# Cache copies queued behind the samples' value windows, and a router fed from unscaled rows in channel halves

## The diff under test

The samples' values windows are issued ahead of that turn's copies instead of behind them, and COPIES moves one copy from the first group to the router stage and one behind the first expert's down weights. PE computes row 2 of the next sample ahead of the fill-ins, and waits for the late values only before kind 2, DVE for the late keys only before the product that reads them. The identity and tile 1 of x are loaded on ACT's queue. In the router, the rows are turned unscaled; the row's scale multiplies the router's result on DVE, which also adds the bias (loaded on all partitions). For tile 1 the channels of w_xo come second half first, the turned rows and the router's product are made in halves of 64 partitions (channel index p*8+k), and its mean square comes from two half sums. ACT makes the scaled rows and tile 1's bf16 parts, POOL only the differences.

```diff
-        COPIES = [5, 1, 3, 1, 2, 2, 2, 2, 2, 2, 3, 2, 1, 3]
+        COPIES = [4, 1, 3, 1, 2, 2, 2, 2, 2, 2, 3, 2, 2, 2]
...
                 if b in ROUND_AT:
                     slim_round(ROUND_AT[b])
-                else:
-                    copy(COPIES.pop(0))
                 bb, use = place(("pv", b - 1))
                 sp.wait_ge(bank_full[bb], use + 1)
                 window(vwin, i["cache_v_win"], b, v_in)
+                if b not in ROUND_AT:
+                    copy(COPIES.pop(0))
...
+            load(act, "ident", ident[:, :], ident_rows)
+            load(act, "x1", x[:, 1, :], second_rows)
...
             for b in range(1, DEC_B):
-                row(b, 2)
+                if b == 1:
+                    row(b, 2)
...
                 values(b - 1)
+                if b + 1 < DEC_B:
+                    row(b + 1, 2)
...
-            norm_turned(0, P, 9), norm_turned(2, NS, 10)
-            residual("xo", 1, (0,))
+            residual("xo", 0)
+            scale_of(0, P, 9)
+            residual("xo", 2)
             gained("tr3", tb, gff, (0,))
+            scale_of(2, NS, 10)
+            residual("xo", 1, (1,))
+            dve.wait_ge(early_sum, 1)
...
             largest(0)
             gained("tr3", tb, gff, (2,))
-            residual("xo", 1, (1,))
             largest(2)
-            norm_turned(1, P, 11)
+            gained_half(1)
+            residual("xo", 1, (0,))
+            dve.wait_ge(squares, 11)
...
+            dve.sem_inc(scale_in, 1)
+            gained_half(0)
             slots(0)
-            gained("tr3", tb, gff, (1,))
+            tile_onehot(0, 0)
+            largest(1)
             slots(2)
...
-            largest(1), slots(1)
...
-            pair_onehot(0)
+            tile_onehot(0, 2)
+            slots(1)
+            tile_onehot(0, 1).then_inc(onehot_in, 2)
...
+            def turned_half(h):
+                src = x[:, 1, :].rearrange("n (p k) -> n k p", k=KC)
+                for kh in range(2):
+                    ps, s = take(pe, "tr3", 1, h, kh)
+                    for c in range(4):
+                        rows = src[:, 4 * kh + c, 64 * h:64 * h + 64]
+                        out = ps[64 * h:64 * h + 64, P * c:P * c + P]
+                        ins = M(out, rows, ident[:, :], start=True, stop=True) if h else TR(out, rows, ident[:, :])
+                    ins.then_inc(s, 1)
...
             rows_times("xo", 0, ta, P, 0)
             rows_times("xo", 2, ta, NS, SEQ)
+            read_out(pe, "xo", 0, 0), read_out(pe, "xo", 0, 1)
+            turned_rows(0)
+            tile1 = {1: take(pe, "xo", 1, 1)}
+            half_times(1, range(KC))
             pe.wait_ge(loaded["wr"], 16)
             route(0)
+            turned_rows(2)
+            half_times(0, range(KC // 2))
             route(2)
+            turned_half(1)
             position(0)
+            half_times(0, range(KC // 2, KC))
+            route_half(1)
             position(2)
+            turned_half(0)
+            route_half(0)
             position(1)
...
-                pe.wait_ge(xe_in, n + 2)
+                pe.wait_ge(xe_in, 1 if first and i == 0 else n + 2)
```

More of the change, by code:

```diff
@@ L219, in build @@
         gT = att[0:EXPERTS, 5336:5336 + T]
-        brow = att[0:1, 5632:5664]
+        brow = att[:, 5632:5664]
         cntf = att[0:1, 5664:5665]
@@ L295, in build @@
         for b in range(1, DEC_B):
-            add("qb", b, 2), add("pt", b - 1)
+            if b == 1:
+                add("qb", b, 2)
+            add("pt", b - 1)
             if b >= 2:
@@ L304, in build @@
             add("pv", b - 1)
+            if b + 1 < DEC_B:
+                add("qb", b + 1, 2)
             for f in FILL[b, 1]:
@@ L334, in build @@
             add("pvxt", g)
[L335 to L340, removed]
+        add("xo", 0, 0), add("xo", 0, 1), add("xo", 2), add("tr3", 0, 0), add("tr3", 0, 1), add("xo", 1, 1), add("route", 0)
+        add("tr3", 2, 0), add("tr3", 2, 1), add("xo", 1, 0), add("route", 2), add("tr3", 1, 1, 0), add("tr3", 1, 1, 1), add("pos", 0)
+        add("route", 1), add("pos", 2), add("tr3", 1, 0, 0), add("tr3", 1, 0, 1), add("pos", 1), add("count")
         number = {name: n for n, name in enumerate(jobs)}
@@ L441, in build @@
         hparts_in = sem("hparts_in")
+        scale_in = sem("scale_in")
+        rows_in = sem("rows_in")
+        early_sum = sem("early_sum")
+        early_root = sem("early_root")
+        bf_in = sem("bf_in")
+        left_in = sem("left_in")
         gt_full, gt_in = sem("gt_full"), sem("gt_in")
@@ L467, in build @@
         SLIM_LAST = [("mk", 1, 1), ("mv", 1, 1), ("out", 2), ("xq", 7), None]
+        ident_rows, second_rows = i["c_ident"], i["x_prompt"][0, P:2 * P, :]
         block = ctx.enter_context(nc.Block())
@@ L473, in _ @@
         def _(sp):
-            load(sp, "ident", ident[:, :], i["c_ident"])
-            for t in (0, 2, 1):
+            for t in (0, 2):
                 t0, n = TOK[t]
@@ L599, in _ @@
             load(sp, "bdn", bdn, i["b_down"][0])
-            load(sp, "brow", brow, i["b_router"])
+            load(sp, "brow", brow, bass.AP(i["b_router"].tensor, 0, [[0, P], [1, EXPERTS]]))
             load(sp, "expert", expert1, i["c_expert"])
@@ L713, in _ @@
             pool.wait_ge(bank_full[b_], use + 1)
-            pool.wait_ge(normed, 5)
+            pool.wait_ge(rows_in, 1)
             link(nc.gpsimd.tensor_copy(hparts[0][:, 0, :], hn[:, 0, :]))
@@ L729, in _ @@
             pool.wait_ge(hparts_in, 1)
[L730 to L740, removed]
+            for part in range(2):
+                for h in range(2):
+                    c = slice(512 * h, 512 * h + 512)
+                    pool.wait_ge(bf_in, 2 * part + h + 1)
+                    src = hn[:, 1, c] if part == 0 else rest[:, c]
+                    nc.gpsimd.tensor_tensor(rest[:, c], src, hparts[1][:, part, c], ALU.subtract).then_inc(left_in, 1)
+            pool.wait_ge(left_in, 4)
             pool.wait_ge(stored["kv"], 64)
@@ L956, in _, with scaled_rows @@
                 A(ta[:, :, SEQ + 16 * g:SEQ + 16 * g + 16], ps[:, 0:128].rearrange("p (c n) -> p c n", n=16), ACT.Copy).then_inc(s, 1)
[L958 to L967, removed]
+            def scaled_rows(t, n, ks):
+                return A(hn[0:n, t, :].rearrange("n (k p) -> n k p", p=P)[:, ks, :], x[0:n, t, :].rearrange("n (p k) -> n k p", k=KC)[:, ks, :],
+                         ACT.Copy, scale=stat[0:n, 16 + t:17 + t])
@@ new lines, in _ @@
+            read_out(act, "xo", 0, 0), read_out(act, "xo", 0, 1)
+            root(16, P, x[:, 0, :], hn[:, 0, :])
+            read_out(act, "xo", 2)
+            root(18, NS, x[0:NS, 2, :], hn[0:NS, 2, :])
+            act.wait_ge(scale_in, 1)
+            scaled_rows(0, P, slice(0, KC)).then_inc(rows_in, 1)
+            act.wait_ge(scale_in, 2)
+            scaled_rows(2, NS, slice(0, KC)).then_inc(rows_in, 1)
+            act.wait_ge(rows_in, 2)
+            for c in (1, 2):
+                ins = A(hn[NS * c:NS * c + NS, 2, :], hn[0:NS, 2, :], ACT.Copy)
@@ new lines, in _ @@
+            ins.then_inc(tall, 1)
+            read_out(act, "xo", 1, 1)
+            A(hn[:, 1, 512:D], x[:, 1, 512:D], ACT.Square, accum_out=meansq[:, 17:18]).then_inc(early_sum, 1)
+            read_out(act, "xo", 1, 0)
+            link(A(hn[:, 1, 0:512], x[:, 1, 0:512], ACT.Square, accum_out=meansq[:, 36:37]))
+            act.wait_ge(early_root, 1)
+            A(stat[:, 17:18], meansq[:, 36:37], ACT.Sqrt, bias=stat[:, 36:37], scale=1.0 / D).then_inc(squares, 1)
+            act.wait_ge(scale_in, 3)
@@ new lines, in _ @@
+            for h in range(2):
+                c = slice(512 * h, 512 * h + 512)
+                link(scaled_rows(1, P, slice(4 * h, 4 * h + 4)))
+                A(hparts[1][:, 0, c], hn[:, 1, c], ACT.Copy).then_inc(bf_in, 1)
+            for part in (1, 2):
+                for h in range(2):
+                    c = slice(512 * h, 512 * h + 512)
+                    act.wait_ge(left_in, 2 * (part - 1) + h + 1)
+                    A(hparts[1][:, part, c], rest[:, c], ACT.Copy).then_inc(bf_in, 1)
@@ L1034, in norm @@
                 V.tensor_scalar(dst, src, stat[0:n, col:col + 1], None, ALU.mult).then_inc(normed, 1)
-            def norm_turned(t, n, count):
-                norm(16 + t, n, x[0:n, t, :].rearrange("n (p k) -> n k p", k=KC), hn[0:n, t, :].rearrange("n (k p) -> n k p", p=P), count)
             def gained(name, dst, col, tiles=(0, 1, 2)):
@@ L1169, in row @@
                     V.tensor_tensor(pd[:, 0:2, :], pair, ps[:, :].unsqueeze(1).broadcast_to([P, 2, AW]), ALU.mult)
+                    if t == 0:
+                        dve.wait_ge(late_k, b + 1)
                     V.tensor_tensor(pd[:, 2, :], kw[:, 8, :], ps[:, :], ALU.mult).then_inc(s, 1)
@@ L1173, in row @@
                     V.tensor_tensor(pd[:, 1, :], far_first[:, t, :], ps[:, :], ALU.mult)
+                    if t == 0:
+                        dve.wait_ge(late_k, 1)
```

(122 more changed lines are left out.)

## What the kernel has to compute

```python
def _rmsnorm(x, g):
    return x * rsqrt(mean(x * x, -1) + RMS_EPS) * g

def reference(...):
    for xs in (prompt, samples):
        q, k, v, u = split(_rmsnorm(x, g_mix) @ w_in)
        # 8 heads: dilated windows (128,1), (512,4), (2048,16) over cache + new rows, T5 bias
        o_a = merge_branches(...)
        o_b = pool_mix(u)                       # trailing means over 2/4/8/16 rows
        x = x + concat(o_a, o_b) @ w_out
        x = x + cross_attn(_rmsnorm(x, g_x) @ w_xq, mem_k, mem_v) @ w_xo
        x = x + _moe(_rmsnorm(x, g_ff), ...)    # top 4 of 32
    y = _rmsnorm(x, g_final)
    k_win_sample = concat(cache_k_win, k)[:, 4:]    # and v alike

def _moe(h, w_router, b_router, w_gate_up, b_gate_up, w_down, b_down):
    logits = h @ w_router + b_router
    top_v, top_i = lax.top_k(logits, 4)
    gates = softmax(top_v)
    # for each expert, for its rows: clamped SwiGLU, (1024 x 2048) then (1024 x 1024), float32
```

## The kernel as it stood

| | |
|---|---|
| time, median of 3 runs (lowest to highest) | 1409.87 us (1401.8 to 1410.43) |
| profiled execution, time / span | 1409.75 us / 1408.0 us |
| PE, DVE, ACT, POOL busy, share of the span | 89%, 34%, 16%, 5% |
| chain that ended last, by engine | DMA 55%, PE 35%, DVE 5%, ACT 2% |
| of it, DMA wide<-in_w_gate_up | 49% |
| DMA packets, mean rate | 557.14 MB, 396 GB/s |
| granted TensorE clock | 0.968 |

### Its profile

How to read it: one execution, slowest core, us unless ns; L and a number is a source line. 1 busy time by engine, 2 the same in 40 slices (tenths; PEclk the granted TensorE clock), 3 DMA queues, 4 the chain that set the end, 5 groups by cost and what they waited for, 6 DMA issues and landing times.

```text
span 1408.0 us, 16530 instructions
## 1 busy us (share of the span) xinstructions
PE 1255.7 (89%) x6407; PEld 528.5 (38%) x6407; DVE 481.2 (34%) x1037; ACT 230.3 (16%) x448; POOL 67.7 (5%) x69
## 2 busy tenths in 40 slices
PE   7989877989897999998999989999899998999986
PEld 5444323456644433333333333333333333333332
DVE  2387888332326412312232122321223212132124
ACT  1334443211311110110110100110011010011102
POOL 2010000005007000000000000000000000000000
PEclk9999988999997999999999999999999999999998
DMA  9999999998989699999999999999999999999993
GB/s 339 353 381 363 399 397 379 361 370 306 360 354 344 254 431 427 427 429 426 429 428 429 429 429 429 428 430 427 430 427 430 427 429 428 429 429 429 429 428 158
DMA packets 51740, 557.14 MB, mean 396 GB/s; under 512 B 7021, under 2 KB 9301, under 8 KB 15885
## 3 DMA queue, kind: packets, MB, share of 16 engines
q1 hardware_dynamic: 50629, 553.04, 96.0%
q0 software_dynamic: 1072, 3.57, 0.6%
HBM read 552.02 MB, written 71.72 MB: 443 GB/s over the span
## 4 chain that ended last, share of the span: by engine, by line
DMA 55%; PE 35%; DVE 5%; ACT 2%; issue 1%; SPq 1%; DVEq 0%; ACTq 0%; PEldq 0%
DMA wide<-in_w_gate_up 49%; PE bank L1954 12%; DMA wide<-in_cache_v_win 3%; PE bank L1642 3%; PE bank L1983 2%; PE bank L1684 2%; PE bank L1749 2%; PE bank L1512 2%; PE bank L1508 1%; PE bank L1662 1%; DMA slim<-in_w_xq 1%; DMA slim<-in_w_xv 1%; ACT wide L787 1%; PE bank L1737 1%; PE bank L1791 1%
## 5 line engine op out<-in xcount | busy, mean ns | idle before, releaser
L1954 PE MATMUL bank<-wide,att 128*64 128x512 f32 x2048 | 463.3, 596 | 58.5 <-DMA wide<-in_w_gate_up 58.3
L1954 PEld LDWEIGHTS bank<-wide,att 128*64 128x64 f32 x2048 | 139.3, 136 | 362.5 <-issue 228.8
L1983 PE MATMUL bank<-slim,att 128*64 128x512 f32 x1024 | 226.8, 595 | 0.0
L1422 DVE TENSOR_SCALAR att<-bank 128x512 f32<-128x512 f32 x32 | 22.1, 691 | 469.0 <-PE bank L1954 469.0
L1983 PEld LDWEIGHTS bank<-slim,att 128*64 128x64 f32 x1024 | 70.6, 137 | 152.2 <-issue 149.2
L1401 DVE TENSOR_TENSOR x<-x,bank 128x512 f32<-128x512 f32 x68 | 46.6, 685 | 233.1 <-PE bank L1936 226.4
L980 ACT ACTIVATE att<-att 128x512 f32<-128x512 f32 x32 | 20.2, 630 | 517.6 <-DVE att L1422 517.6
L1936 PE MATMUL bank<-tb,att 128*128 128x512 f32 (+1 forms) x192 | 84.7, 611 | 1.8 <-ACT tb L989 1.3
L989 ACT ACTIVATE tb<-bank 64x512 f32<-64x512 f32 x64 | 37.8, 591 | 234.1 <-PE bank L1983 233.7
L1662 PE MATMUL bank<-slim,ta 128*128 128x512 f32 x128 | 57.8, 601 | 0.5 <-DMA slim<-in_w_xv 0.3
L1176 DVE TENSOR_REDUCE small<-wide 128x24 f32<-128x1536 f32 x28 | 49.1, 1753 | 1.0
(11 more groups left out here) (290 smaller groups left out, 1153.1 us busy)
## 6 DMA issues: line engine op xcount, KB each, us to landing
wide<-in_w_gate_up SPq DMA_DIRECT2D x128, 2048.0 KB, 25.4
slim<-in_w_down SPq DMA_DIRECT2D x64, 2048.0 KB, 22.0
out_k_win_sample<-in_cache_k_win SPq DMA_DIRECT2D x16, 2044.0 KB, 25.3
out_v_win_sample<-in_cache_v_win SPq DMA_DIRECT2D x16, 2044.0 KB, 22.9
wide<-in_w_in SPq DMA_DIRECT2D x8, 1024.0 KB, 15.8
wide<-in_cache_v_win SPq DMA_DIRECT2D x8, 1024.0 KB, 7.5
wide<-in_cache_mem_k SPq DMA_DIRECT2D x8, 1024.0 KB, 24.4
wide<-in_cache_mem_v SPq DMA_DIRECT2D x8, 1024.0 KB, 14.7
```

What stands on the lines that cost most here:

```text
L1954: ins = M(bk[half[h], :], rows[:, k, :], wide[:, k, c:c + 512], start=False, stop=k == KC - 1)
L1983: ins = M(bank_y[half[h], :], aT[:, f % 4, f // 4, :], slim[:, f, 512 * h:512 * h + 512], start=f == 0, stop=f == KC - 1)
```

## Expected

The experts' weights were taken to bound the step's end, so an earlier start of their stream counts: router 7, moved copy 5 and values' window 2 make 14 us, 1409.9 - 14 = 1396 us, range 1386 to 1406.

## On the chip

Slower: a run takes 0.72% more time than it did.

The changed kernel takes 1416.01 us (median of 8 runs, 1413.47 to 1419.97); the kernel before, over 8 runs, 1406.88 us (1400.87 to 1410.43). The ratio is 1.0072, 95% interval 1.0048 to 1.0095: slower by 0.7%, where 1396 us was forecast. The profiled execution of the changed kernel took 1413.47 us, its span is 1411.7 us; it is the fastest of its kernel, and the one of before was among the slowest of its own, so the two traces stand 3.7 us apart and the medians 9.1 us.

The account below looks back on a forecast made before the run.

Parts of the forecast that it names:

- a gain of 2 us: Samples' attention: putting the values' window ahead of the copies shortens its flight, 2 us over the six samples.
- The flight of 10.43 us: Samples' attention: the values' window's time from issue to landing before the change, which the swap was to shorten.
- The strongest way to the other side: Attention: keys behind two copies (10.6 us), DVE stalls, PE clock falls, routing's gain lost: 1413 us; slower by over 1%: 0.07.
- The moved copy: Front and router stage: one copy of 2.044 MB leaves the full front for idle time, everything after comes 5 us earlier.
- The router: 7 us forecast: Routing ahead of the experts: scale, half of turn and product, root and one-hots leave the path; first expert 7 us earlier.
- Half of the router's product: Router, tile 1: half is turned and multiplied ahead of its last residual; half of turn and product saves 2.8 us.
- Nothing turned waits for the scale: Router, tile 1: rows are turned without waiting for their scaling, which takes 1.15 us off.
- the 3 us estimated with the root: Router: root and one-hots were estimated to save 3 us ahead of the first expert.
- The prediction's frame: Step's end: experts' weights bound it, streaming at full DMA share once the first expert computes, so its start counts.

## Looking back

### Why the prediction was wrong

**The main cause of the slower time: by the swap of copies and values' windows, the copies stand in front of the next keys and come one turn later.** The prediction took this swap for a gain of 2 us. As the only edit to the kernel before it cost 22.4 us (1427.98 against 1405.59 us), and undoing it alone in the changed kernel brought 15.0 us (1416.01 to 1400.97 us). Two things came of it. The keys' windows, issued 2 to 3 us behind the values' before, now follow the copies: median flight 18.2 us instead of 10.3, and DVE, which turns them into scores, waited 13.6 us for them and for the part that ACT makes of them, against 2.1 us before. And while SP waits for the values' buffer, the copies issued ahead of the wait are the work of the DMA. As each group now comes a turn later, the turn of the fourth sample has none and that of the second one instead of two: the DMA engines were idle for 6.2 us of 180 to 200 us and for 5.6 us of 130 to 150, where before they were full.

The DMA was full in this stage before, so a gap in it is time. Of the 150 us from 115 to 265 us it was idle for about 3 us before, 15 us in the changed kernel (1416 us), 20 us with the swap as the only edit (1428 us), 2 us in the changed kernel with the swap undone (1401 us), and 5 us with one of the two copies moved back ahead of the wait (1400 us; keys' flight 11.8 us). What the late keys and the missing copies cost each was not separated: every run that moved a copy across the values' window changed both.

The step that failed is the balance of the swap: it counted what the values gain from going ahead of the copies and put what goes behind the copies, and the turns that lose their copies, at nothing in the sum. The values' side was read right in kind and was small. In the kernel before, the second of two copies was still landing for 8 us of the values' flight, and with it out of the way the values' median flight fell from 7.9 to 6.4 us, 1.5 us, where the keys lost 7.9. The flight of 10.43 us was no measure of what there was to win, for the window's first piece still took 4.7 us where it met an empty queue (the window issued at 190.3 us in the changed kernel) and 7.6 us there, with the next keys issued 2.6 us behind it. The turns were miscounted too: copies and values' windows change places in five turns, not six, and four windows of keys come behind them.

The Trainium skill, page "DMA: Bandwidth & Descriptors", section "Queues, rings and completion order", says that each DMA engine takes up the descriptors of a ring in ring order; by that rule, what is issued ahead is a delay for what is issued behind, and these traces agree: 7.9 us more for the keys behind 4.09 MB of copies.

A second victim was not foreseen: the round of w_xv weights at the fourth sample has no copies of its own, but it queues behind those of the sample before and its keys. PE waited 6.2 us for it in one piece, and the stretch between two values' windows there grew from 22.6 to 29.3 us. It is the largest growth of a stretch in the changed kernel's attention; with one copy moved back it was 22.6 us again.

**The strongest way to the other side was named, and priced low.** The prediction's adverse case, keys behind two copies with DVE stalling by 2 to 3 us in each of six samples, gave 1413 us, and 7 chances in 100. Measured were 1416.0 us. The mechanism is in part the one named; that the numbers lie so near is luck in part, for DVE's waits were three of up to 4.8 us and not six, and the w_xv round and the empty queue were not in the case. The numbers read before the change bore it out better than 7 in 100: DVE was busy 45 of 50 us and the DMA all of them, so there was no slack to spend elsewhere; and the slack of the keys' windows, which the prediction did not work out, can be estimated at 10.4 us at most (20.7 us from sample to sample, less their flight of 10.3 us), no more than the 10.6 us of two copies at 5.3 us.

**The moved copy: right as far as the runs show.** Forecast were 5 us for taking one copy out of the full front and running it in the router's idle time. With only the list of copies put back the changed kernel took 1420.56 us, 4.6 us more (the intervals overlap slightly). The front was not quite as full as said, for its DMA share in 50 to 100 us fell from 1.00 to 0.93 with the copy gone.

**The router: 7 us forecast, 0.9 us in the trace, none that can be seen in the time.** With the router's edits alone the kernel took 1409.40 against 1405.59 us (ratio 0.9986 to 1.0038), and from the first w_xo product to the first expert 63.96 instead of 64.84 us. In the changed kernel the stretch is 62.73 us. Three terms were mis-sized:

- Half of the router's product was to be off the path (1.8 us), and half of the turning (1.0 us). Splitting by partitions halves nothing: the late half, 64 partitions, took 3.59 us for its 16 instructions, as the whole had taken with 128 (granted clock 0.50 during it in either trace, the lower level of 1.2 GHz). The count of instructions and their columns is unchanged; the late half of the turning likewise kept 8 instructions (1.92 us in the changed kernel, 1.97 for the whole before). The early half of the product was therefore an addition (1.94 us, at a granted clock of 1.00, which is 2.4 GHz) and not half of a given work. The Trainium skill, page "TensorE: Matmul & The Clock Gate", section "Why this matters for your kernels", says that a single matmul with a contraction of 32 takes the same time as one with 128; for 64 against 128 the traces show the same, with 3.59 us for either.
- "Nothing turned waits for the scale" held for PE, not for DVE. In its program the scale's root comes ahead of the gain of the turned rows, and in the changed kernel it waits 1.1 us for ACT's half sum: last residual 444.88, gain 449.62, 4.7 us (7.1 before). That saved 2.4 us.
- The work that was pulled ahead stands in front of the last residual: it came 40.5 us after the first w_xo product before and 42.1 us with the router alone, 1.6 us later. From there to the last one-hots are 15.3 instead of 17.5 us, and 6.5 instead of 6.8 us to the first expert: 1.6 - 2.2 - 0.3 = -0.9 us. The one-hots made early did not save the 3 us estimated with the root.

**The frame held, but for the clock.** The prediction's frame was that the experts' weights stream without a gap behind the first expert, so that its start sets the end. From 540 to 1300 us the DMA share is 1.00 or 1.01 in the trace of every kernel, and from the first expert to the end of the span are 944.9 us before, 945.8 us after and 945.3 to 947.1 us in four of the other five. With the router's edits alone it was 950.1 us: the first expert began 0.6 us earlier and the end came 4.7 us later. There the granted clock was 0.84 in 460 to 470 us and 0.74 in the 10 us behind (0.96 and 1.00 before), with PE busy 7.36 of the first 10 us (7.58 before). The first expert's second group took 6.44 us instead of 3.65, its down product 8.68 instead of 7.09, and the next down weights were issued 4.5 us later, which is the loss. That group took 4.77 and 4.87 us in two of the four other traces with the new router, and 3.65 us in both traces with the old one. Whether the new router brings the lower clock, or these executions had it by chance, stays open.

### What to carry to other kernels

Read the order of a queue from the issue times and the waits between them, not from the program's lines: a copy that is issued ahead of a wait fills the queue while the issuer stands, and costs what comes after the wait only what of it has not landed by then (here about 1.5 us of flight). Before moving bulk transfers, list what is issued behind their new place, not only what was behind the old one, and compare its slack with the bulk's own time. Splitting a matmul's contraction over partitions to start half of it early duplicates its instructions; it pays only where the engine is idle in the early place and the late half is shorter in instructions, which here it wasn't.

### What was not expected of the hardware

Issuing can itself take long. Behind the copies and keys, SP's eight issues of the w_xv weights took 13.2 us, where they took 3.7 us before:

```profile
155.26 3.69 SPq L508 DMA_DIRECT2D slim<-in_w_xv  x8
```

```profile
147.70 13.22 SPq L515 DMA_DIRECT2D slim<-in_w_xv  x8
```

They began 7.6 us earlier than before and ended 2.0 us later, and the values' window of the fourth sample was issued right behind them, at 161.0 us. With one copy on either side of the values' window the eight took 8.4 us. And the step between harmless and harmful is sharp: with one copy (2.044 MB) between values and keys, and one ahead of the wait, the time was 1400.0 us; with both between them it was 1416.0 us.
